# Sixteen modulation units of a decoder trunk summed on VectorE instead of TensorE, and a region of on-chip tiles moved to a multiple of 128 bytes

**Profiler page.** One profiled execution on the slowest core, in us unless ns is written; L12 is line 12 of the kernel. 1 busy time (PEld: TensorE's weight loads), 2 busy tenths in 40 slices (PEclk: granted clock), 3 DMA queues, 4 the chain that ended last, 5 costly groups with the idle time before them and its releaser, 6 DMA issues.

```text
span 1384.6 us, 19502 instructions
## 1 busy us (share of the span) xinstructions
PE 1300.9 (94%) x6279; PEld 1030.6 (74%) x6279; DVE 1033.3 (75%) x1434; ACT 875.6 (63%) x1347; POOL 33.5 (2%) x53
## 2 busy tenths in 40 slices
PE   4999889999989998869999999999999999999996
PEld 1886667777768866648878788788788788887884
DVE  5745664444355446679999899899999998998997
ACT  2645543343335465357877877777878778778784
POOL 0000000000000000000000000000000000000000
PEclk9999989999999996869999999999999999999998
DMA  9967835877643570349999999999999999999990
GB/s 366 382 260 278 302 135 181 312 263 271 241 166 140 197 304 1 129 167 370 372 381 369 375 377 365 365 389 376 372 370 374 376 371 375 371 361 362 384 390 31
DMA packets 66291, 414.32 MB, mean 299 GB/s; under 512 B 6976, under 2 KB 13376, under 8 KB 19264
## 3 DMA queue, kind: packets, MB, share of 16 engines
q1 hardware_dynamic: 63664, 404.22, 76.5%
q0 software_dynamic: 2304, 8.39, 1.6%
q10 hardware_dynamic: 272, 1.05, 0.2%
HBM read 404.46 MB, written 9.18 MB: 299 GB/s over the span
## 4 chain that ended last, share of the span: by engine, by line
PE 79%; issue 10%; DVE 5%; ACT 2%; DMA 2%; SPq 1%; DVEq 0%; ACTq 0%; POOL 0%; POOLq 0%
PE bank L1455 23%; PE bank L1457 23%; PE bank L1456 23%; PE bank L1473 2%; DMA raw<-in_w_static 2%; PE bank L1507 2%; DVE w_lo L478 2%; PE bank L1569 2%; PE bank L1703 1%; PE bank L1598 1%; ACT w_hi L472 1%; PE bank L1582 1%; PE bank L1797 1%; PE bank L1499 0%; DVE tmp L1251 0%
## 5 line engine op out<-in xcount | busy, mean ns | idle before, releaser
L478 DVE TENSOR_TENSOR w_lo<-raw,w_hi 128x1024 fp32r<-128x1024 f32 (+2 forms) x662 | 764.1, 1207 | 126.4 <-ACT w_hi L472 117.6
L472 ACT ACTIVATE w_hi<-raw 128x1024 fp32r<-128x1024 f32 (+2 forms) x662 | 648.9, 1042 | 56.4 <-PE bank L1457 55.5
L1455 PE MATMUL bank<-w_hi,xg_hi 128*128 128x512 f32 x704 | 285.3, 405 | 4.3 <-DVE xg_lo L1365 4.3
L1457 PE MATMUL bank<-w_hi,xg_lo 128*128 128x512 f32 x704 | 277.3, 394 | 0.0
L1456 PE MATMUL bank<-w_lo,xg_hi 128*128 128x512 f32 x704 | 276.0, 392 | 0.0
L1455 PE MATMUL bank<-w_hi,TH 128*128 128x512 f32 (+2 forms) x400 | 156.8, 392 | 3.7 <-ACT TH L682 2.2
L1455 PEld LDWEIGHTS bank<-w_hi,xg_hi 128*128 128x128 f32 x704 | 132.9, 189 | 29.4 <-issue 4.7
L1457 PEld LDWEIGHTS bank<-w_hi,xg_lo 128*128 128x128 f32 x704 | 132.6, 188 | 29.1
L1457 PE MATMUL bank<-w_hi,TL 128*128 128x512 f32 (+2 forms) x400 | 153.6, 384 | 0.0
L1456 PE MATMUL bank<-w_lo,TH 128*128 128x512 f32 (+2 forms) x400 | 153.6, 384 | 0.0
L1456 PEld LDWEIGHTS bank<-w_lo,xg_hi 128*128 128x128 f32 x704 | 133.1, 189 | 25.4
(11 more groups left out here) (287 smaller groups left out, 1175.4 us busy)
## 6 DMA issues: line engine op xcount, KB each, us to landing
raw<-in_w_moe SPq DMA_DIRECT2D x264, 1024.0 KB, 5.1
raw<-in_w_static SPq DMA_DIRECT2D x103, 1024.0 KB, 6.6
raw<-in_w_static SPq DMA_DIRECT2D x8, 576.0 KB, 6.5
raw<-in_w_static SPq DMA_DIRECT2D x4, 768.0 KB, 15.7
y_scr<-consts SPq DMA_DIRECT2D x4, 512.0 KB, 9.0
results<-y_scr SPq DMA_DIRECT2D x4, 512.0 KB, 7.3
x<-in_x SPq DMA_DIRECT2D x1, 1024.0 KB, 7.8
gate_a<-in_b_ada SPq DMA_DIRECT2D x2, 512.0 KB, 8.9
```

The costliest lines, as they stand in the source:

```text
L472: nc.scalar.activation(w_hi[:, u.hi_slot, hs], raw[:, u.slot, cs], ACT.Copy).then_inc(hi_ready, 1)
L478: nc.vector.tensor_tensor(w_lo[:, u.slot, cs], raw[:, u.slot, cs], w_hi[:, u.hi_slot, hs].bitcast(F32), ALU.subtract).then_inc(lo_ready, 1)
L1455: nc.tensor.matmul(dst, hi, wh, start=first, stop=False)
L1457: return nc.tensor.matmul(dst, lo, wh, start=False, stop=last)
```

**Starting point.**

| | before |
|---|---|
| time, median of 3 runs (lowest to highest) | 1386.49 us (1386.14 to 1388.1) |
| the profiled execution: its own time | 1386.45 us |
| span of its trace | 1384.6 us |
| TensorE matmul busy | 1300.9 us, 94% |
| TensorE weight load busy | 1030.6 us, 74% |
| VectorE busy | 1033.3 us, 75% |
| ScalarE busy | 875.6 us, 63% |
| mean rate of DMA | 299 GB/s |
| chain of waits, by engine | TensorE 79%, issue 10%, VectorE 5%, ScalarE 2%, DMA 2% |

**Reference program.**

```python
cond = jax.nn.silu(c)                       # (1, 1024)
for l in range(2):
    mod = cond @ w_ada[l] + b_ada[l]        # (1, 6 * 1024)
    sh_a, sc_a, gt_a, sh_f, sc_f, gt_f = jnp.split(mod[:, None, :], 6, axis=-1)
    h = rms_norm(x, g_attn[l]) * (1.0 + sc_a) + sh_a
    x = x + (1.0 + gt_a) * token_mixer(h, ...)      # two kinds of attention
    h = rms_norm(x, g_ffn[l]) * (1.0 + sc_f) + sh_f
    if l % 2 == 0:
        y = (jax.nn.silu(h @ w1) * (h @ w3)) @ w2   # D_FF = 2816
    else:
        y = moe_ffn(h, ...)                         # 8 experts, top 2
    x = x + (1.0 + gt_f) * y
return rms_norm(x, g_final)
```

**Patch.** The units of layer 1's first two batches are not multiplied on TensorE. VectorE multiplies each with its 128 entries of `cond`, one on each partition, and adds it to `acc` (128x2048 f32), one instruction for each unit. Once per batch TensorE sums `acc` over the partitions: 16 matmuls with a 128x128 block of `acc` as weights and one column of ones for the columns, and one 512 wide with a matrix of ones as weights for each gate half. The slot of `raw` is freed by VectorE's instruction. ScalarE no longer copies sums for these batches. The units are spread over points 1 to 17. Apart from that the region which holds the tiles of the attention and of the dense and expert stages starts at a multiple of 128 bytes instead of 64.

```diff
-ADA_DENSE = {5: 2, 6: 2, 7: 2, 8: 1, 9: 1, 13: 2, 14: 2, 15: 2, 16: 1, 17: 1}
+ADA_DENSE = {1: 1, 2: 2, 3: 1, 4: 1, 5: 1, 6: 1, 7: 1, 10: 1, 11: 1, 12: 1, 13: 1, 14: 1, 15: 1, 16: 1, 17: 1}
+
+ADA_VECTOR = ((1, 0), (1, 1))
...
-    for _, _, split in UN:
-        at += 2 if split else 1
+    vector_unit = {}
+    for n, (name, _, split) in enumerate(UN):
+        if name[0] == "ada" and name[1:3] in ADA_VECTOR:
+            vector_unit[n] = len(vector_unit) + 1
+        else:
+            at += 2 if split else 1
         done_of.append(at)
...
-        region = top[0]
+        region = (top[0] + 127) // 128 * 128
...
+        acc = at_offset("acc", [P, UNIT], F32, mT_at + 16384)
...
-        DENSE_STAGES = {1: (0, 2, 2), 3: (0, 2, 3), 11: (1, 0, "cols"), 19: (1, 1, "cols"), 21: (1, 1, 0)}
-        DENSE_TAKES = {1: (0, 2, 2), 2: (0, 2, 3), 6: (1, 0, "cols"), 10: (1, 1, "cols")}
+        DENSE_STAGES = {1: (0, 2, 2), 3: (0, 2, 3), 9: (1, 0, "cols"), 19: (1, 1, "cols"), 21: (1, 1, 0)}
+        DENSE_TAKES = {1: (0, 2, 2), 2: (0, 2, 3), 5: (1, 0, "cols"), 10: (1, 1, "cols")}
...
-                if n >= RAW:
+                if n - RAW in vector_unit:
+                    sp.wait_ge(ada_summed, vector_unit[n - RAW])
+                elif n >= RAW:
                     sp.wait_ge(unit_done, done_of[n - RAW])
...
-                if j in (5, 9):
-                    ada_partials(1, (j - 5) // 4)
...
+            def ada_sum(l, b, k):
+
+                u = Unit(("ada", l, b, k))
+                dve.wait_ge(raw_loaded[u.slot], u.loaded)
+                if k == 0:
+                    if ADA_VECTOR.index((l, b)):
+                        dve.wait_ge(ada_comb, ada_last[ADA_VECTOR[ADA_VECTOR.index((l, b)) - 1]])
+                    nc.vector.tensor_scalar(acc[:], raw[:, u.slot, :], cond[:, 0:1], None, ALU.mult).then_inc(ada_summed, 1)
+                else:
+                    dve.wait_ge(ada_summed, vector_unit[u.n] - 1)
+                    nc.vector.scalar_tensor_tensor(acc[:], raw[:, u.slot, :], cond[:, k:k + 1], acc[:], ALU.mult, ALU.add).then_inc(ada_summed, 1)
...
                 dve_lo(dve, split_unit(h0 + ffn_index[("A", j)] + 3))
+                sums_at(2 * j)
                 act_part(j, 2, 0)
                 dve_lo(dve, split_unit(h0 + ffn_index[("B", j)] + 3))
                 if j:
                     dve_lo(dve, split_unit(h0 + ffn_index[("C", j - 1)] + 3))
+                sums_at(2 * j + 1)
...
             def ada_combine(l, b, stage):
 
-                i = ada_batches.index((l, b))
+                if (l, b) in ADA_VECTOR:
+                    pe.wait_ge(ada_summed, vector_unit[unit_of[("ada", l, b, ADA_UNITS - 1)]])
+                    pe.wait_ge(ada_used, ada_stage[(l, b, stage)] - 1)
+                    if stage == "cols":
+                        for c in range(4):
+                            for g in range(4):
+                                ins = nc.tensor.matmul(ADA[:, 4 * c + g:4 * c + g + 1], acc[:, g * NB + c * P:g * NB + (c + 1) * P], ones[:, 0:1],
+                                                       start=True, stop=True)
+                    else:
+                        ins = nc.tensor.matmul(ADA, ones[:], acc[:, stage * NB:(stage + 1) * NB], start=True, stop=True)
+                    ins.then_inc(ada_comb, 1)
+                    return
+                i = pe_batches.index((l, b))
...
             def dense_point(point):
                 for item in in_dense.get(point, []):
-                    ada_unit(*item)
+                    if item[0:2] not in ADA_VECTOR:
+                        ada_unit(*item)
                 if point in DENSE_STAGES:
                     ada_combine(*DENSE_STAGES[point])
```

More of the change, by code:

```diff
@@ L352, in build @@
         ada_part, ada_comb, ada_used = sem("ada_part"), sem("ada_comb"), sem("ada_used")
-        mod_ready = sem("mod_ready")
+        mod_ready, ada_summed = sem("mod_ready"), sem("ada_summed")
         ssq_ready, pool_step, rstd_ready, xn_ready = sem("ssq_ready"), sem("pool_step"), sem("rstd_ready"), sem("xn_ready")
@@ L408, in build @@
         ada_batches = [(l, b) for l in range(DEPTH) for b in range(3)]
+        pe_batches = [b for b in ada_batches if b not in ADA_VECTOR]
         ada_gates = {0: (), 1: (0, 1), 2: (2, 3)}
@@ L648, in ada_partials @@
             def ada_partials(l, b):
-                i = ada_batches.index((l, b))
+                i = pe_batches.index((l, b))
                 act.wait_ge(unit_done, Unit(("ada", l, b, ADA_UNITS - 1)).done)
                 if i >= 2:
-                    act.wait_ge(ada_comb, ada_last[ada_batches[i - 2]])
+                    act.wait_ge(ada_comb, ada_last[pe_batches[i - 2]])
                 nc.scalar.activation(ada_p[:, i % 2, :], ADA, ACT.Copy).then_inc(ada_part, 1)
@@ L1270, in aT_lo_part, with sums_at @@
                 nc.vector.tensor_tensor(aT[tiles][1][:, j % 2, 0:w], b[:, 0:w], aT[tiles][0][:, j % 2, 0:w].bitcast(F32), ALU.subtract).then_inc(aT_lo_ready, 1)
+            def ada_sum(l, b, k):
[8 more added lines that the diff above has]
+                    nc.vector.scalar_tensor_tensor(acc[:], raw[:, u.slot, :], cond[:, k:k + 1], acc[:], ALU.mult, ALU.add).then_inc(ada_summed, 1)
+            in_dense = ada_in_dense()
+            def sums_at(point):
+                for item in in_dense.get(point, []):
+                    ada_sum(*item)
             layer_attention(0)
```

**Effect.** Faster: a run takes 0.67% less time than it did.

| | kernel before | changed kernel |
|---|---|---|
| median (lowest to highest) | 1386.92 us (1386.14 to 1388.1, 4 runs) | 1378.63 us (1374.45 to 1379.68, 4 runs) |
| profiled execution: time, span | 1386.45 us, 1384.6 us | 1374.45 us, 1372.5 us |

The ratio is 0.9933, with a 95% interval of 0.9913 to 0.9952: 8.3 us faster. The profiled execution of the changed kernel is the fastest of its four, so its trace shows a gain of 12.1 us where the medians show 8.3.

The account below looks back on a forecast made before the run. TensorE was taken to set the pace in the dense stage, and to be 99.5% busy in the expert stage. 1386.5 - 11.6 (net off TensorE) + 0.8 (waits) = 1375.7 us, range 1371 to 1381.

Parts of the forecast that it names:

- Cost of the units on TensorE: Dense stage: removing sixteen modulation units, 128 matmuls, saves some 16.4 us; net of added column sums, 11.6 us off TensorE.
- The column sums: Dense stage, TensorE: 8 matmul records per batch become 32, about 3.3 us for 0.9; two batches add 4.8 us.
- Waits for VectorE: Dense stage, TensorE ahead of act_f: one sum costs nothing, the two sums at point 2 up to 1 us.
- The way to a slower kernel that the prediction named: Dense stage: long sums delay w_lo and act_f, TensorE waits 1.2 us at fifteen points; about 1393 us; slower 0.04.
- The shift of the experts' tiles should do nothing: Dense and expert stages: moving the tiles changes nothing, as products on TH and dense_aT have the same 188 ns weight load.

Follow-up runs that it names:

- second set: The changed kernel run once more with no edit, beside the kernel before: median 1376.78 us (4 runs), ratio 0.9926.

**Why the prediction was right, and what it missed.**

The prediction was 1375.7 us, with 1371 to 1381 as its range, from 11.6 us saved on TensorE, 0.8 us of waits for VectorE, and nothing for the new place of the region. The kernel took 1378.63 us against 1386.92, and in a second set 1376.78 against 1388.07.

The main cause of the gain is what it said. The dense stage is bound by TensorE, which is busy for 205.60 of its 207.29 us, and the sixteen modulation units left its queue; the dense stage went from 207.29 to 198.33 us. Moving the units alone, with the region where it had been, took the kernel from 1388.07 to 1380.63 us. The rest of the 11.3 us, 2.9 to 3.85 us, came from the region's new place, to which the prediction gave nothing.

- **Cost of the units on TensorE: right.** Sixteen units were put at 16.4 us, from two that cost the stream 2.05 us. With the clock kept up, by spreading the column sums over four places, the dense stage became 12.2 us shorter (207.29 to 195.06); the forecast was 11.6 us net of the column sums.
- **The column sums: the number of instructions right, the clock missed.** That is the term of the sum that was mis-sized. Once per batch TensorE adds up VectorE's sums over the partitions, in a row of 32 one-column matmul records; a row was put at 3.3 us and took 3.49. But each row in the changed kernel was followed by a stretch at 1.2 GHz (granted clock 0.50 from 375 to 377.5 us), in which the products start 0.43 us apart. It costs 1.6 us per batch: spreading the same matmuls over four places took 3.27 us off the dense stage and brought the kernel from 1376.78 to 1373.01 us. Eight products at 0.43 us in place of 0.23 are the same 1.6 us. The prediction had read the clock of 1.00 from the old stage and carried it over to one with other work in it.
- **Waits for VectorE: smaller than said.** Up to 1 us was put down for two sums in one place. The sums took 2.35 us each, close to the estimate of 2.3 (1.28 for the first of a batch), and from 205 to 385 us no matmul waited for them; the one wait behind them, at the last group of products, grew from 1.47 to 1.67 us. VectorE's waits for ScalarE, which itself follows TensorE, fell by 35.7 us in that stretch, and the sums took 35.5. The way to a slower kernel that the prediction named, TensorE waiting about 1.2 us at each of fifteen points, did not occur.
- **"The shift of the experts' tiles should do nothing": wrong.** With the region put at a multiple of 128 bytes in the kernel before, and nothing else, the time fell from 1388.07 to 1385.17 us, and the expert stage, from its first product on the tile xg_hi to its last but one on xg_lo, from 756.1 to 753.0 us. With the region put back in the changed kernel it was 756.3 us again. The prediction compared the duration of a weight load, 188 ns on either side. That is the wrong row: what a product costs is the distance from its start to the next one's. TH and dense_aT are two tiles whose blocks are weights in the dense stage. In the timeline of before, the first and the last product of a run on TH and its rest TL (18 products) and of one on dense_aT (24 products), one right behind the other:

```profile
259.65 0.39 PE L1455 MATMUL bank<-w_hi,TH 128*128 128x512 f32 x1
...
263.50 0.39 PE L1457 MATMUL bank<-w_hi,TL 128*128 128x512 f32 x1
263.73 0.39 PE L1455 MATMUL bank<-w_hi,dense_aT 128*128 128x512 f32 x1
...
269.00 0.39 PE L1457 MATMUL bank<-w_hi,dense_aT 128*128 128x512 f32 x1
```

  TH lies ahead of the region and did not move: 3.85 us over 17 distances, 0.2265 us each. dense_aT lies in the region: 5.27 us over 23 distances, 0.2291 us each. Both multiply w_hi and w_lo; what differs in the rows is the weights' tile. After the change the same run on dense_aT goes from 276.23 to 281.44 us, 0.2265 each. In the expert stage all weights lie in the region. Before, twenty products there:

```profile
1001.08 0.39 PE L1455 MATMUL bank<-w_hi,expert_aT 128*128 128x512 f32 x1
...
1005.43 0.39 PE L1456 MATMUL bank<-w_lo,xg_hi 128*128 128x512 f32 x1
```

  After, eighteen:

```profile
1000.84 0.39 PE L1483 MATMUL bank<-w_hi,expert_aT 128*128 128x512 f32 x1
...
1004.69 0.39 PE L1485 MATMUL bank<-w_hi,xg_lo 128*128 128x512 f32 x1
```

  0.2289 us each against 0.2265 (4.35 us over 19 distances, 3.85 over 17). With the region put back in the changed kernel, 24 such products were 0.2287 us apart. On the 3168 products of the stage a difference of 0.0024 us would be 7.6 us; 3.0 were measured. One part of the rest is in the traces: the products right behind a group of transposes start no closer together after than before (eight distances take 1.83 us from 1015.51 us before and from 1039.39 after). Another is that the changed kernel's expert stage began with more time at the low clock (0.73 over its first 10 us against 0.86). How the rest divides isn't settled, nor why the place matters: the region holds other tiles as well, and the traces show only that the weights' tile is what goes with the distance. The start addresses weren't read; the place of TH, rounded up to 64 bytes like all tiles ahead of the region, isn't known.

Two misses have opposite signs, 3.3 us lost to the clock in the dense stage and 3.0 us won in the expert stage, and that they nearly cancel is luck. The range would have held with either alone: the kernel took 1380.63 us with the region put back and 1373.01 us with the column sums spread, and 1371 to 1381 was said. The Trainium skill, in "SBUF — State Buffer", section "Operand start alignment", asks of an fp32 operand only that it starts at a multiple of 4 bytes, and says that this is about legality and not speed. Both places fulfil that, and the runs here show 3 us between them.

That the profiled executions differ by 12.1 us and the first medians by 8.3 is the spread of the executions, which within the first set goes with the mean granted clock (0.966 at 1374.45 us, 0.963 at 1379.35 and 1379.68). It is no rule for every kernel: with the column sums spread, 1372.7 us went with 0.963 and 1374.22 with 0.965. In which stage the slower ones lost it can't be told, as only one was traced in each set.

**What to carry to other kernels.**

Work that left a saturated TensorE for an engine whose idle time was spent waiting for its neighbours was nearly pure gain here; read each transfer from the distance between starts, and check that the receiving engine's waits aren't on TensorE's path. Don't put a long row of very narrow matmuls into a stream that runs at full clock: split it between wide products, which here gave 3.8 us for the same instructions. And measure the place of the weights' tiles as a change of its own: what is paid on thousands of matmuls was found here in the distance of their starts, averaged over a run of twenty, and not in the duration of the weight load.

**What was not expected of the hardware.**

- A row of 32 one-column matmul records, 3.49 us in which TensorE never paused, was followed by a stretch at 1.2 GHz. Eight at a time between products of 512 columns were not.
- Moving the region of the weights' tiles from a multiple of 64 bytes to one of 128 brought products of 512 columns 0.0024 us closer together in the runs read (0.2289 us to 0.2265), with a weight load of 188 ns either way.
- On VectorE the first pass of a batch, a product of 128x2048 f32 with a scalar for each partition, took 1281 ns; the passes that also add acc took 2347. The Trainium skill, in "VectorE: DVE Perf Modes", section "The perf-mode tier table", has 1227 ns for an fp32 tensor_scalar of 2048 elements in SBUF and 2293 ns for tensor_tensor; the trace agrees to within 5% if the pass with a second tensor is set beside the latter.
